# The order of loads and products in the modulation stage of an adaLN layer on eight cores

## Chip, cores and metric

One Trainium2 chip, one program on all 8 cores. There is no exchange between the cores: each computes the output of its own 64 latent tokens, and for this every core computes keys, gates and norms of all 768 tokens itself. The metric is device time in microseconds of the slowest core, median of 3 runs. Before the change it is 454.69 us.

## Reference

A layer of a hybrid backbone: 512 latent tokens `x` and 256 context tokens `ctx`, width 1024, one adaLN modulation for each of the two groups.

```
mod   = silu(c) @ w_mod + b_mod                 # shift, scale, gate; the same with c_ctx for the context
h     = rms(x) * gain * (1 + scale) + shift     # hc the same from ctx
f, b  = h @ W_f, h @ W_b                        # gate logits of two scans, 8 heads of 128 each, 768 tokens
k, v, i, q, hq, zA, zH, g = h @ W_...           # the other projections
o_a   = differential attention(q, k, v);  o_h = two-directional gated scan(hq, f, b, i)
y     = (gA * (norm(o_a) * silu(zA) @ w_ba) + gH * (norm(o_h) * silu(zH) @ w_bh)) @ w_out
x     = x + gate * y
```

## The kernel before

Everything is float32; where precision matters a matmul is done as three, with each operand split into a high and a low half (`mm3`, L484 to L486: high x high, high x low, low x high). 128 partitions hold a block of 128 of the 1024 channels (`KB` = 8 blocks); the tokens are 6 tiles of 128 (`TILES`). Weights come in units of 1 MB (256 columns) or 0.5 MB (one head of gate f or b), in the order of the list `UNITS`, by one loop on the SyncE queue (L454 to L464). Each unit goes to a buffer (`RAW`), and ahead of its load SP waits until the last user of this buffer is done (`released`). So SP's waits also hold back every load behind them.

The stage that is changed is the first. In it:

- **Token path.** Three loads bring two tiles each (`tokens_load`). ScalarE squares them and sums the rows (`squares`, L975), GpSimd makes the inverse root (L1611, L1612), the tile is scaled in place (`x_scale`: even tiles on ScalarE, L998, odd ones on VectorE, L1309), TensorE transposes it (`x_transposes`, L639, into PSUM banks 0 and 1 or 5 and 6), and a copy takes it to `xnT` (`xT_copy`: tiles 0 to 3 on VectorE, L1314, tiles 4 and 5 on ScalarE, L980).
- **Modulation path.** `w_mod`'s shift and scale come in 8 units `MOD[0]` to `MOD[7]`, in four pairs. For each, TensorE computes a product in strips (`mod_product`, L543, 16 matmuls), ScalarE copies it (`prod_copy`, L967), TensorE joins the strips (`mod_join`, L559, 4 matmuls), and after a pair VectorE makes shift and scale of two channel blocks from it (`mod_finish`, L1292 to L1296, semaphore `mod_final`).
- **h.** For channel block k, ScalarE applies shift and scale (`modulate(k)`, L991 and L992; it needs all six tiles and `mod_final` of its pair), VectorE splits it into halves (`h_parts(k)`, L1301 and L1303), GpSimd copies the own tokens.
- **Gate blocks.** Gate weights are split by ScalarE (`split_hi`, L956) and VectorE (`split_lo`, L1261) into one of three buffers `wgate`. `gate_f_block(h, k)` is 3 matmuls of 512 tokens for one channel block, `gate_b_block` 3 of 512 and 3 of 256. The first heads' blocks (`first_f`, `first_b`) are written among the last modulation products, since channel block k can be used as soon as h's block k is there. ScalarE then takes the logits through a sigmoid (`gate_copy_f`, L1039, and `gate_copy_b`, L1045). Head 0's f logits lie in bank 0, b's in banks 1 and 2.

Behind this stage follow head 1's gates, the units of `hq` and `q` (`own_product`, L491), the other heads, the keys, attention, scans and the tail. In each engine's program the order is written out by hand, so that an instruction waits for all that is ahead of it on its engine. For gates, `SPLIT_AFTER` says after which step the next weights are split: b1's after f0's copy, into the buffer that f0 had. f1's weights are split last in the stage, as its buffer `wgate[2]` shares its place with `wraw_spare`, the buffer of modulation unit 7.

The order of TensorE in the stage: product 0, transposes 0 and 1, product 1, transposes 2 and 3, product 2, transposes 4 and 5, products 3 to 5, with each join among the next product; then f0's blocks 0 to 2, product 6, f0 3, b0 0, join 6, product 7, b0 1, join 7, and the rest of f0 and b0. The order of the loads: tokens 0, unit 0, tokens 1, unit 1, tokens 2, units 2 to 5, f0, b0, units 6 and 7, f1, b1, tables, then `hq`.

## Time and profile before

| | |
|---|---|
| median of 3 runs | 454.69 us (454.52 to 455.5) |
| the profiled execution | 454.47 us |
| its span on the slowest core (core 1) | 452.6 us; the other cores 449.6 to 452.1 us |
| TensorE busy | 421.9 us, 93% of the span |
| VectorE, ScalarE, GpSimd busy | 213.3, 153.1, 69.7 us |
| HBM read | 75.88 MB, 168 GB/s over the span |
| mean DMA rate, slices 2 to 5 of 40 (11 to 57 us) | 331 to 343 GB/s |

All times of the trace are from the start of the span on the named core. A row of the timeline has: start, length (from the first to the end of the last where there are several), engine, line, operation, output <- inputs, shapes, count, and in brackets the idle time of the engine before it and what ended it. "PEclk" is the clock of TensorE that was granted, as a share of 2.4 GHz: 1.00 is 2.4 and 0.50 is 1.2 GHz.

### The profile page before, as it was taken

How to read it: one execution, taken by the hardware profiler on the slowest of the kernel's cores; microseconds unless marked ns; L12 is line 12 of the kernel's file. 1: busy time of each engine (PE TensorE's matmuls, PEld its weight loads, DVE VectorE, ACT ScalarE, POOL GpSimd, SP SyncE). 2: the span in 40 equal slices, each digit the busy share in tenths (PEclk: the TensorE clock that was granted, in tenths of full speed). 3: DMA queues.
4: the chain of work that ended last, by engine and by line, in shares of the span. 5: the costliest groups of instructions: out<-in, count | busy, mean ns of one | idle time of the engine just before them, and what ended most of it. 6: DMA issues, size and time to landing. Idle time of an engine off the chain costs nothing.

```text
span 452.6 us, 7589 instructions; the slowest of 8 cores (449.6 to 452.6 us)
## 1 busy us (share of the span) xinstructions
PE 421.9 (93%) x2780; PEld 327.0 (72%) x2780; DVE 213.3 (47%) x432; ACT 153.1 (34%) x276; POOL 69.7 (15%) x89
## 2 busy tenths in 40 slices
PE   0774999999999999999999999998999999999997
PEld 0543688378787776778988988986877777787654
DVE  1426478527544777555367445337565841000022
ACT  3457252314221432122065243124664663110120
POOL 0102000000000010010338756133500000100010
PEclk9967799999999999999999999999999999999999
DMA  7999942796244350831705521022004048974494
GB/s 229 331 343 340 336 152 94 230 326 234 105 154 162 139 188 0 239 133 39 242 1 188 188 94 65 29 94 93 1 1 184 4 185 238 331 291 140 145 297 187
DMA packets 12739, 76.62 MB, mean 169 GB/s; under 512 B 1376, under 2 KB 1952, under 8 KB 5024
## 3 DMA queue, kind: packets, MB, share of 16 engines
q1 hardware_dynamic: 12704, 76.15, 49.7%
q8 instruction: 22, 0.36, 0.3%
q14 instruction: 13, 0.11, 0.1%
HBM read 75.88 MB, written 0.26 MB: 168 GB/s over the span
## 4 chain that ended last, share of the span: by engine, by line
PE 90%; DMA 5%; DVE 2%; issue 1%; ACT 1%; SPq 1%; POOL 0%; DVEq 0%; ACTq 0%; POOLq 0%
PE PS L484 19%; PE PS L485 18%; PE PS L486 18%; PE PS L491 14%; DMA wraw<-w_units 5%; PE PS L807 3%; PE PS L760 2%; PE PS L629 2%; PE PS L628 2%; PE PS L717 2%; PE PS L778 2%; PE PS L543 1%; PE PS L704 1%; PE PS L787 1%; PE PS L639 1%
## 5 line engine op out<-in xcount | busy, mean ns | idle before, releaser
L484 PE MATMUL PS<-hT,wgate 128*128 128x512 f32 (+1 forms) x192 | 71.1, 370 | 2.7 <-DVE wgate L1261 2.7
L485 PE MATMUL PS<-hT,wgate 128*128 128x512 f32 (+1 forms) x192 | 68.9, 359 | 0.0
L486 PE MATMUL PS<-hT,wgate 128*128 128x512 f32 (+1 forms) x192 | 68.7, 358 | 0.0
L484 PE MATMUL PS<-wkey,hT 128*128 128x256 f32 x192 | 55.4, 288 | 0.0
L486 PE MATMUL PS<-wkey,hT 128*128 128x256 f32 x192 | 54.3, 283 | 0.0
L485 PE MATMUL PS<-wkey,hT 128*128 128x256 f32 x192 | 54.3, 283 | 0.0
L484 PEld LDWEIGHTS PS<-hT,wgate 128*128 128x128 f32 x192 | 36.7, 191 | 12.8 <-issue 7.7
L485 PEld LDWEIGHTS PS<-hT,wgate 128*128 128x128 f32 x192 | 36.7, 191 | 5.5 <-issue 0.5
L486 PEld LDWEIGHTS PS<-hT,wgate 128*128 128x128 f32 x192 | 36.7, 191 | 5.5
L484 PEld LDWEIGHTS PS<-wkey,hT 128*128 128x128 f32 x192 | 36.8, 192 | 1.3 <-issue 0.8
L485 PEld LDWEIGHTS PS<-wkey,hT 128*128 128x128 f32 x192 | 36.8, 192 | 0.0
L486 PEld LDWEIGHTS PS<-wkey,hT 128*128 128x128 f32 x192 | 36.8, 192 | 0.0
L1428 DVE TENSOR_REDUCE ssn<-raw 128x8 f32<-128x512 f32 x12 | 8.2, 686 | 44.9 <-ACT raw L1102 44.9
L1101 ACT ACTIVATE raw<-PS 128x512 f32<-128x512 f32 x12 | 7.2, 598 | 58.8 <-PE PS L486 45.6
L491 PE MATMUL PS<-wraw,hown 128*64 128x512 f32 x104 | 24.9, 603 | 0.0
L1612 POOL TENSOR_TENSOR rrn<-rrn,mhalf 128x8 f32<-128x8 f32 x12 | 22.3, 1855 | 2.1 <-POOL rrn L1611 0.5
L1261 DVE TENSOR_TENSOR wgate<-wraw,wgate 128x1024 fp32r<-128x1024 f32 x11 | 13.5, 1227 | 17.7 <-ACT wgate L956 17.7
L543 PE MATMUL PS<-wraw,cond 128*32 128x256 f32 x48 | 5.0, 512 | 17.7 <-DMA wraw<-w_units 17.7
L491 PE MATMUL PS<-wraw_side,hown 128*64 128x512 f32 x88 | 20.9, 602 | 0.0
L484 PE MATMUL PS<-ATh,hk 128*128 128x512 f32 x48 | 20.4, 425 | 0.0
L484 PE MATMUL PS<-wTh,hk 128*128 128x512 f32 x48 | 19.6, 408 | 0.2 <-issue 0.2
L485 PE MATMUL PS<-ATl,hk 128*128 128x512 f32 x48 | 19.1, 398 | 0.0
(233 smaller groups left out, 777.7 us busy)
## 6 DMA issues: line engine op xcount, KB each, us to landing
wraw<-w_units SPq DMA_DIRECT2D x32, 1024.0 KB, 9.3
wraw_side<-w_units SPq DMA_DIRECT2D x14, 1024.0 KB, 10.3
wraw_summed<-w_units SPq DMA_DIRECT2D x4, 1024.0 KB, 14.8
wraw<-w_f SPq DMA_DIRECT2D x7, 512.0 KB, 7.4
xt<-tokens SPq DMA_DIRECT2D x3, 1024.0 KB, 12.9
wraw_more<-w_units SPq DMA_DIRECT2D x3, 1024.0 KB, 11.6
wraw<-w_b SPq DMA_DIRECT2D x4, 512.0 KB, 7.7
wraw_side<-w_b SPq DMA_DIRECT2D x4, 512.0 KB, 10.1
```

The lines of the kernel that those rows point to most:

```text
L484: mm(dst, xh, yh, start=first, stop=False)
L485: mm(dst, xh, yl, start=False, stop=False)
L486: return mm(dst, xl, yh, start=False, stop=last)
L491: done = mm(dst[tile_rows(a), :], stationary, token_columns(raw, a), start=(k == first), stop=(k == last))
L543: last = mm(ps[3 + o % 2][strip, 0:UC], cond[:, k, :], wraw[RAW[n]][:, k, :], start=(k < STRIPS), stop=(k >= KB - STRIPS))
L628: mm(dst, kf[:, s, f_at[t]], qdec[:, s, 0, :], start=True, stop=False)
L629: last = mm(dst, kb[:, s, b_at[t]], qdec[:, s, 1, :], start=t not in f_at, stop=True)
L717: last = mm(ps[5][0:TOK, t], mixK[:, t], mixQ[:, t], start=True, stop=True)
L760: last = nc.tensor.transpose(two(b)[:, k * P:(k + 1) * P], src, ident)
L807: done = mm(dst[tile_rows(a), jj * P:(jj + 1) * P], sums[:, k, h * TOK:(h + 1) * TOK], quarter(n, kk)[:, h * P:(h + 1) * P], start=(k == 0 ...
L1261: v.tensor_tensor(s[:, 1, :, 0:w], raw_unit(n), s[:, 0, :, 0:w].bitcast(F32), ALU.subtract).then_inc(lo_ready, 1)
L1612: g.tensor_tensor(dst, dst, mhalf[:, 0:dst.shape[-1]], ALU.pow).then_inc(done, 1)
```

## The change

Loads: tokens 0 and 1 go first, then unit 0, tokens 2, units 1 to 3; f0 and b0 come ahead of unit 4 and f1 ahead of unit 6. Unit 7 gets the buffer `wraw_top` over the first two token tiles, so its load waits for their transposes, and `wraw_spare` goes.

Scaling of all six tiles is on VectorE. Of the transposed tiles ScalarE copies 0, 1 and 5, VectorE 2, 3 and 4. TensorE transposes tiles 0 and 1 ahead of product 0, the others among products 0 to 2. Three gates (f0, b0, f1) have blocks among the modulation blocks, and f1's logits lie in bank 6 (`F_OUT`). ScalarE and VectorE have their lists ordered to match; f1's weights are split behind `modulate(4)` and `h_parts(4)`.

```diff
--- before.py
+++ after.py
@@ -121,7 +121,7 @@
...
         UNITS.append(("k", KEY_UNIT_AFTER.index(_s)))
-for _s, _ahead in ((("f", 0), MOD[6]), (("b", 0), MOD[6]), (("f", 2), ("q", 0)), (("b", 2), ("q", 2)), (("f", 3), ("q", 2)),
+for _s, _ahead in ((("f", 0), MOD[4]), (("b", 0), MOD[4]), (("f", 1), MOD[6]), (("f", 2), ("q", 0)), (("b", 2), ("q", 2)), (("f", 3), ("q", 2)),
                    (("b", HEADS - 1), ("gA", 0))):
@@ -145,7 +145,7 @@
...
-SIDE, MORE, SPARE, SCANS, KEYS, TOPS, SUMMED = 3, 6, 7, 8, 9, 10, 11
+SIDE, MORE, SCANS, KEYS, TOPS, SUMMED = 3, 6, 7, 8, 9, 10
 BUFFERS = SUMMED + 4
@@ -155,7 +155,7 @@
...
     if _unit in MOD:
-        RAW.append(MOD.index(_unit))
+        RAW.append(TOPS if _unit == MOD[7] else MOD.index(_unit))
     elif _unit in LATE:
@@ -172,6 +172,7 @@
...
 MOD_OUT = (7, 2, 7, 5)
+F_OUT = {1: 6}
 SCAN_OUT, ATT_OUT, TURNED, WBH_OUT, WBA_OUT, MT_OUT, WO_OUT = 2, (3, 4), (5, 5, 7), 6, (2, 0), (3, 5), (1, 4)
@@ -287,7 +288,7 @@
...
         ATl = place("ATl", [P, TILES, HO], F32R, offset=A0)
-        wraw += [place("wraw_more", [P, KB, UC], offset=A0 + 4096), place("wraw_spare", [P, KB, UC], offset=X + 16384),
+        wraw += [place("wraw_more", [P, KB, UC], offset=A0 + 4096),
                  place("wraw_scan", [P, KB, UC], offset=scans), place("wraw_key", [P, KB, UC], offset=scans + 8192)]
@@ -338,8 +339,8 @@
...
         ssx_ready, rrx_ready = sem("ssx_ready"), sem("rrx_ready")
-        even_scaled, odd_scaled = sem("even_scaled"), sem("odd_scaled")
-        xT_ready, xT_copied, xT_last, h_ready = sem("xT_ready"), sem("xT_copied"), sem("xT_last"), sem("h_ready")
+        x_scaled = sem("x_scaled")
+        xT_ready, xT_dve, xT_act, h_ready = sem("xT_ready"), sem("xT_dve"), sem("xT_act"), sem("h_ready")
         h_hi, h_lo, own_ready = sem("h_hi"), sem("h_lo"), sem("own_ready")
@@ -450,12 +451,15 @@
...
+            tokens_load(0)
             for n in range(len(UNITS)):
-                if n < TILES // 2:
-                    tokens_load(n)
+                if n < TILES // 2 - 1:
+                    tokens_load(n + 1)
                 before = BEFORE[n]
...
                     released(sp, before)
+                if UNITS[n] == MOD[7]:
+                    sp.wait_ge(xT_ready, 2)
                 if UNITS[n] in LATE:
@@ -553,7 +557,7 @@
...
                 elif pair == 3:
-                    pe.wait_ge(xT_last, 2)
+                    pe.wait_ge(xT_act, 3)
                 for cb in range(2):
@@ -565,18 +569,18 @@
...
                 w = split_buffer(split_index("f", h))
-                last = mm3(ps[0].rearrange("p (a b) -> p a b", b=TC), w[:, 0, k, 0:P], w[:, 1, k, 0:P],
+                last = mm3(ps[F_OUT.get(h, 0)].rearrange("p (a b) -> p a b", b=TC), w[:, 0, k, 0:P], w[:, 1, k, 0:P],
                            toks(0), toks(1), k == 0, k == KB - 1)
...
-            def first_f(*ks):
+            def first_f(h, *ks):
...
                     if k == 0:
-                        lo_wait(pe, split_index("f", 0))
+                        lo_wait(pe, split_index("f", h))
                     h_wait(pe, k)
-                    gate_f_block(0, k)
+                    gate_f_block(h, k)
@@ -631,47 +635,55 @@
...
             def x_transposes(t):
-                pe.wait_ge(odd_scaled if t % 2 else even_scaled, t // 2 + 1)
+                pe.wait_ge(x_scaled, t + 1)
                 if t >= 2:
-                    pe.wait_ge(xT_copied, t - 1)
+                    pe.wait_ge(*((xT_act, t - 1) if t < 4 else (xT_dve, t - 3)))
                 b = 5 * (t % 2)
...
+            x_transposes(0)
+            x_transposes(1)
             pe.wait_ge(sc_ready, 1)
             mod_product(MOD[0][1])
-            x_transposes(0)
-            x_transposes(1)
-            mod_product(MOD[1][1], 0, 4)
-            mod_join(MOD[0][1])
-            mod_product(MOD[1][1], 4, KB)
             x_transposes(2)
             x_transposes(3)
-            mod_product(MOD[2][1], 0, 4)
+            mod_join(MOD[0][1])
+            mod_product(MOD[1][1])
+            x_transposes(4)
             mod_join(MOD[1][1])
-            mod_product(MOD[2][1], 4, KB)
-            x_transposes(4)
             x_transposes(5)
-            for o in range(3, 6):
-                mod_product(MOD[o][1], 0, 4)
-                mod_join(MOD[o - 1][1])
-                mod_product(MOD[o][1], 4, KB)
+            mod_product(MOD[2][1])
+            mod_product(MOD[3][1], 0, 4)
+            mod_join(MOD[2][1])
+            mod_product(MOD[3][1], 4, KB)
+            mod_join(MOD[3][1])
+            first_f(0, 0, 1, 2)
+            mod_product(MOD[4][1])
+            first_b(0, 1)
+            mod_join(MOD[4][1])
+            first_b(2)
+            mod_product(MOD[5][1])
+            first_f(0, 3)
             mod_join(MOD[5][1])
-            first_f(0, 1, 2)
+            first_b(3)
             mod_product(MOD[6][1])
-            first_f(3)
-            first_b(0)
+            first_f(1, 0, 1, 2, 3)
             mod_join(MOD[6][1])
             mod_product(MOD[7][1])
-            first_b(1)
+            first_f(0, 4)
             mod_join(MOD[7][1])
-            first_f(4, 5)
-            first_b(2, 3, 4, 5)
-            first_f(6)
+            first_b(4)
+            first_f(0, 5)
+            first_b(5)
+            first_f(1, 4, 5)
+            first_f(0, 6)
             first_b(6)
-            first_f(7)
+            first_f(0, 7)
+            first_f(1, 6)
             first_b(7)
+            first_f(1, 7)
@@ -720,7 +732,7 @@
...
                 if what == "f":
-                    if at[0] > 0:
+                    if at[0] > 1:
                         gate_f_logits(*at)
@@ -938,9 +950,7 @@
...
                 raw_wait(act, n)
-                if m == 2:
-                    released(act, index("mod", 7))
-                elif RING <= m < GATE_SPLITS:
+                if RING <= m < GATE_SPLITS:
                     split_wait(act, m - RING)
@@ -978,12 +988,12 @@
...
                 f(xnT[:, :, 0, t * P:(t + 1) * P], two(5 * (t % 2)).rearrange("p (k t) -> p k t", k=KB),
-                  ACT.Copy).then_inc(xT_last, 1)
+                  ACT.Copy).then_inc(xT_act, 1)
...
                 act.wait_ge(mod_final, k // 2 + 1)
-                act.wait_ge(xT_copied, 4)
-                act.wait_ge(xT_last, 2)
+                act.wait_ge(xT_dve, 3)
+                act.wait_ge(xT_act, 3)
                 if k >= 4:
@@ -992,38 +1002,31 @@
...
-            def x_scale(i):
-
-                act.wait_ge(rrx_ready, i + 1)
-                f(xt[:, 2 * i, :], xt[:, 2 * i, :], ACT.Copy, scale=rrx[:, 2 * i:2 * i + 1]).then_inc(even_scaled, 1)
-
             squares(0)
-            x_scale(0)
             squares(1)
+            xT_copy(0)
+            xT_copy(1)
             prod_copy(*MOD[0])
-            x_scale(1)
             squares(2)
             prod_copy(*MOD[1])
-            x_scale(2)
+            xT_copy(5)
+            modulate(0)
             prod_copy(*MOD[2])
-            xT_copy(4)
-            xT_copy(5)
+            modulate(1)
             prod_copy(*MOD[3])
-            modulate(0)
-            modulate(1)
+            split_hi(split_index("f", 0))
+            modulate(2)
+            split_hi(split_index("b", 0))
+            modulate(3)
             prod_copy(*MOD[4])
-            modulate(2)
             prod_copy(*MOD[5])
-            modulate(3)
-            split_hi(split_index("f", 0))
             modulate(4)
-            split_hi(split_index("b", 0))
+            split_hi(split_index("f", 1))
             modulate(5)
...
             modulate(7)
-            split_hi(split_index("f", 1))
@@ -1036,8 +1039,9 @@
...
                 act.wait_ge(f_ready, h + 1)
-                f(gate_k[:, 0, h * TOK:(h + 1) * TOK], ps[0][:, 0:TOK], ACT.Sigmoid, scale=-1.0)
-                f(kf[:, s, :], ps[0][:, TOK:512], ACT.Sigmoid, scale=-1.0).then_inc(f_copied, 1)
+                logits = ps[F_OUT.get(h, 0)]
+                f(gate_k[:, 0, h * TOK:(h + 1) * TOK], logits[:, 0:TOK], ACT.Sigmoid, scale=-1.0)
+                f(kf[:, s, :], logits[:, TOK:512], ACT.Sigmoid, scale=-1.0).then_inc(f_copied, 1)
@@ -1306,36 +1310,35 @@
...
                 dve.wait_ge(rrx_ready, i + 1)
-                v.tensor_scalar(xt[:, 2 * i + 1, :], xt[:, 2 * i + 1, :], rrx[:, 2 * i + 1:2 * i + 2], None,
-                                ALU.mult).then_inc(odd_scaled, 1)
+                for t in (2 * i, 2 * i + 1):
+                    v.tensor_scalar(xt[:, t, :], xt[:, t, :], rrx[:, t:t + 1], None, ALU.mult).then_inc(x_scaled, 1)
...
                 v.tensor_copy(xnT[:, :, 0, t * P:(t + 1) * P], two(5 * (t % 2)).rearrange("p (k t) -> p k t", k=KB)
-                              ).then_inc(xT_copied, 1)
+                              ).then_inc(xT_dve, 1)
             x_scale(0)
-            xT_copy(0)
-            xT_copy(1)
             x_scale(1)
             xT_copy(2)
+            xT_copy(3)
             x_scale(2)
-            xT_copy(3)
+            xT_copy(4)
             mod_finish(0)
             h_parts(0)
+            h_parts(1)
             mod_finish(1)
-            h_parts(1)
+            split_lo(split_index("f", 0))
             h_parts(2)
+            split_lo(split_index("b", 0))
+            h_parts(3)
             mod_finish(2)
-            split_lo(split_index("f", 0))
-            h_parts(3)
             h_parts(4)
-            split_lo(split_index("b", 0))
+            split_lo(split_index("f", 1))
             h_parts(5)
...
             h_parts(7)
-            split_lo(split_index("f", 1))
             h_wait(dve, KB - 1)
```

## Rows read from the trace of the kernel before

**Rows 1.** spans and granted clock of two of the eight cores

```profile
core 1: 452.6 us, clock 0.981
core 2: 449.6 us, clock 0.980
```

**Rows 2.** windows view of core 1: busy us per engine, PEclk, DMA share, GB/s

```profile
78.20:452.60 374.40, 367.32 (x2429) 285.91 (x2428) 173.94 (x348) 118.98 (x220) 62.16 (x70) 1.00 0.44 150
```

**Rows 3.** timeline of TensorE, first product of hq, cores 1 and 2

```profile
78.21 3.65 PE L491 MATMUL PS<-wraw_side,hown 128*64 128x512 f32 x16
...
75.28 3.65 PE L491 MATMUL PS<-wraw_side,hown 128*64 128x512 f32 x16
```

**Rows 4.** waits of TensorE on core 1: total us, times, longest

```profile
PE PS L543 <- DMA wraw<-w_units: 17.7, 3, 12.7
```

**Rows 5.** timeline of TensorE on core 1, first stage

```profile
18.91 0.64 PE L543 MATMUL PS<-wraw,cond 128*32 128x256 f32 x8 [1.58 <-DMA wraw<-w_units]
...
20.59 1.98 PE L639 MATMUL PS<-small,xt 128*128 128x128 f32 x16
...
33.73 1.07 PE L543 MATMUL PS<-wraw_side,cond 128*32 128x256 f32 x16
...
44.36 0.77 PE L484 MATMUL PS<-hT,wgate 128*128 128x512 f32 x1 [2.71 <-DVE wgate L1261]
...
48.47 1.94 PE L543 MATMUL PS<-wraw_more,cond 128*32 128x256 f32 x16
...
54.78 0.50 PE L559 MATMUL PS<-small,prod 128*128 128x2 f32 x4
...
62.51 0.40 PE L484 MATMUL PS<-hT,wgate 128*128 128x512 f32 x1
...
63.20 0.40 PE L484 MATMUL PS<-hT,wgate 128*128 128x512 f32 x1
...
64.27 0.47 PE L484 MATMUL PS<-hT,wgate 128*128 128x512 f32 x1
```

**Rows 6.** timeline of ScalarE on core 1

```profile
22.41 1.06 ACT L975 ACTIVATE sqx<-xt 128x1024 f32<-128x1024 f32 x1 [2.08 <-DMA xt<-tokens]
...
41.42 1.04 ACT L956 ACTIVATE wgate<-wraw 128x1024 fp32r<-128x1024 f32 x1
...
56.48 0.82 ACT L991 ACTIVATE htmp<-xnT,modT 128x512 f32<-128x512 f32 x1 [2.21 <-DVE modT L1296]
...
63.46 0.22 ACT L1039 ACTIVATE gate_k<-PS 128x64 f32<-128x64 f32 x1 [3.42 <-PE PS L486]
```

**Rows 7.** timeline of GpSimd on core 1

```profile
25.38 0.70 POOL L1612 TENSOR_TENSOR rrx<-rrx,mhalf 128x2 f32<-128x2 f32 x1
```

**Rows 8.** timeline of VectorE on core 1

```profile
12.82 0.75 DVE L1309 TENSOR_SCALAR xt<-xt,rrx 128x1024 f32<-128x1024 f32 x1 [7.75 <-POOL rrx L1612]
...
57.89 0.56 DVE L1301 CAST hT<-htmp 128x768 fp32r<-128x768 f32 x1 [1.72 <-ACT htmp L992]
...
61.00 1.22 DVE L1261 TENSOR_TENSOR wgate<-wraw,wgate 128x1024 fp32r<-128x1024 f32 x1
...
65.17 1.22 DVE L1261 TENSOR_TENSOR wgate<-wraw_side,wgate 128x1024 fp32r<-128x1024 f32 x1 [1.40 <-ACT wgate L956]
```

**Rows 9.** windows view of core 1 around the first gate block

```profile
36.70:40.00 3.30, 1.15 (x12) 0.68 (x12) 2.88 (x8) 2.15 (x6) 0.68 (x2) 1.00 1.01 343
40.20:44.36 4.16, 0.99 (x5) 0.96 (x5) 3.46 (x8) 3.37 (x6) 0.84 (x2) 0.50 0.99 326
44.36:50.20 5.84, 5.84 (x25) 3.38 (x25) 5.25 (x7) 2.34 (x4) 1.53 (x2) 0.50 1.01 328
```

**Rows 10.** timeline of SP's queue on core 1

```profile
21.63 0.60 SPq L464 DMA_DIRECT2D wraw_spare<-w_units  x1
```

**Rows 11.** DMA view of core 1: last, us from issue to landing

```profile
wraw_spare<-w_units SPq DMA_DIRECT2D x1, 1024.0 KB, 21.7
```

**Rows 12.** windows view of core 2 ahead of its first gate block

```profile
32.60:42.60 10.00, 4.35 (x28) 2.32 (x25) 5.79 (x15) 5.31 (x9) 1.32 (x3) 0.50 1.00 330
```

## Prediction

> **What bounds the kernel now.** I read the cores first, then the waits of TensorE, then the start of the kernel in order of time, and last the clock. The span of the slowest core (core 1) is 452.6 us, that of the fastest 449.6 [rows 1]. The window view splits core 1's span at 78.2: behind it TensorE is busy for 367.3 of 374.4 us at clock 1.00 [rows 2]. 78.2 is where the product of `hq`'s unit 0 (L491) begins; on core 2 the same product begins at 75.28 [rows 3], 2.9 us earlier, and core 2's span is 3.0 us shorter. On each of the two, 374.3 to 374.4 us follow. So the span is the time at which that product starts, plus 374.4; the other cores start it between these two ends (8 in all, mean 76.5). The change is to be judged by one number: when does `hq` 0 start? Around the span the profiled execution has 1.87 us (454.47 less 452.6), and it lies 0.2 us under the median of 454.69.
>
> Ahead of `hq` 0 there are two stretches. From 44.36 on TensorE never waits: blocks of the gates f0 and b0, with the last two modulation products between them, then f1 and b1. Ahead of 44.36 it mostly waits: 17.7 us for modulation units [rows 4], and last 2.7 us for the low half of f0's weights [rows 5]. Only the first stretch has slack to give, and what is moved out of the second must find room in it.
>
> **The head of the stage.** Loads land in the order of issue, so a swap of two loads of 1 MB is a swap of two landing times. Modulation unit 1 landed at 18.9 [rows 5], token pair 2 at 22.4 [rows 6]. Tokens first: pair 2 takes 18.9, unit 1 takes 22.4. From pair 2's landing to its roots on GpSimd were 3.7 us (22.41 to 25.38 + 0.70) [rows 6, 7]; ScalarE has to copy product 0 first now, so 0.5 more: roots at 23.1. VectorE scales two tiles in 0.75 us each [rows 8] (the first part of ScalarE's work goes away here, but VectorE does two in series for one): 24.6. Transposes 4 and 5 (1 us each at full clock, by two tiles in 1.98 [rows 5]) with a join between them: 27.2; the copy of tile 5 on ScalarE 1.0: 28.3. Unit 1 landed at 22.4, product 1.07, join 0.5 and the finish on VectorE 0.8 are done by 27. So `modulate(0)` starts at 28.3 to 28.8. Then in series: `modulate` 1.4 (56.48 on ScalarE to 57.89 on VectorE [rows 6, 8]), two `h_parts` 3.1 (57.89 to 61.00) and a hand-over for the second 0.1, `mod_finish(1)` 0.8 (join 7 ends at 55.28, `modulate(6)` starts at 56.48: 1.2 [rows 5, 6], of which 0.4 are hand-overs), f0's low half 1.22 [rows 8] and 0.25 to TensorE: 28.5 + 1.4 + 3.2 + 0.8 + 1.2 + 0.3 = **35.4**, 35.5 taken. f0's load isn't late: it is now 7.6 MB into the stream, which is about 30 us. Before, the first f0 block ran at 44.36 on core 1 and at about 42.9 on a mean core (76.5 less the 33.6 that follow). Term a: **-7.4 us**.
>
> **What moves in.** In the old order products 4 and 5 and their joins were done ahead of the first block; now they stand among the blocks, where TensorE is dense. A product takes 1.07 and a join 0.5 at full clock [rows 5]. Term b: 2 x 1.57 = **+3.1 us**. The transposes at the head and the third gate's blocks move, but their amount is unchanged: a block of f is 0.69 (62.51 to 63.20), one of b 1.07 (63.20 to 64.27) [rows 5], f1's 8 blocks were dense before and still are. That its bank is 6 costs nothing: the copies of odd tiles are long over.
>
> **The new wait.** TensorE's new order is f0 0-2, product 4, b0 0-1, join 4, b0 2, product 5, f0 3, join 5, b0 3, product 6, f1 0-3. At full clock this is to join 5: 2.1 + 1.07 + 2.1 + 0.5 + 1.07 + 1.07 + 0.7 + 0.5 = 9.1 us. The clock is not full: on core 1 TensorE worked for 1.15 us between 36.7 and 40, the clock was 0.50 from 40.2 on, and it stayed at 0.50 through the first 5.8 us of dense blocks [rows 9]; the product in it took 1.94 for 1.07 [rows 5]. at that ratio (0.55) 5.8 us hold only 3.2 us of work; 2.6 to 2.7 are lost. The new start is preceded by the same sparse work (two products and two joins between 29 and 35), so I take the same 2.7, which old and new order then share. Join 5 ends at 35.5 + 9.1 + 2.7 = 47.3. Now f1's first block: its low half (L1261) stands on VectorE behind `mod_finish(2)` and `h_parts(4)`, its high half (L956) on ScalarE behind `modulate(4)`, and this needs `mod_final` 3, so join 5. In series from join 5: finish and hand-overs 1.2, modulate 1.4, `h_parts` 1.6 with the high half's 1.04 beside it on ScalarE, low half 1.1 from start to the end of its write, 0.2 to TensorE [rows 5, 6, 8]: 47.3 + 5.5 = 52.8. TensorE has b0 3 and product 6 to do, 2.1 us, until 49.4. Term c: it stands still for **3.4 us**, with everything queued behind it: join 6, product 7, and with them h6 and h7. In the old order f1 was split after all this and nobody waited for it. Units 6 and 7 are no cover: they land near 42 and 45 (unit 7 was issued at 21.63 [rows 10] and landed 21.7 later [rows 11], at 43.3, and it has the 0.5 MB of f1 ahead of it now), so they are there and lie idle.
>
> **The clock after it.** On core 1 the clock fell behind the sparse stretch from 36.7 to 40, and at the dense restart the full clock was back only after 5.8 us [rows 9]. To stand still from 49.4 to 52.8 should do this once more. Term d: **+2.7 us**, with ends 0 (the clock stays) and +3.2 (one microsecond longer at half clock).
> The Trainium skill ("TensorE: Matmul & The Clock Gate", section "HAM oscillation — how this bites in real kernels") has it that waits between bursts of matmuls cost the restart anew each time, as every burst then starts cold; by that rule term d is 2.7, without it 0, and the row of the first restart agrees with the rule.
>
> **The hand-over to b1.** b1's weights are split into the buffer of f0, so after f0's last block. From that block's end to b1's low half it took 3.0 us (63.46 on ScalarE to 65.17 + 1.22 on VectorE) [rows 6, 8]; 5.5 us of f1 hid it. Now f1's blocks are mostly done ahead of it, and only f1 6, b0 7, f1 7 follow f0 7: 2.4 us. With 0.3 to TensorE, term e: **+0.9 us**.
>
> SP: b0 and units 4 and 5 are now queued behind SP's wait for product 1, at about 24; units 2, 3 and f0 (2.5 MB) are still under way then and last until 31, so no gap: 0. Unit 7 waits for two transposes that are over at 17: 0. VectorE ends this stage some 4 us later against TensorE's order (b1's split, then the decays), but it had 2.8 us of idle time before the query gate and more later; I put it at 0, with +1 as the bound.
>
> **Sum.** -7.4 + 3.1 + 3.4 + 2.7 + 0.9 = +2.7 for a mean core. The slowest core lay 1.7 above the mean; what makes this spread (how the clock falls on each core's work) stays, so the slowest core moves as the mean does: 454.47 + 2.7 = 457.2, and **457.0** taken, since the clock's term is nearer its upper end than its lower.
>
> **Rivals.** *The clock stays up (faster).* One mechanism, TensorE's clock in two places: if the denser transposes and products at the head keep it at 1.00 into the first f0 blocks, 2.7 is gained against the old order, join 5 comes that much earlier, and if the 3.4 us of standing still don't bring it down, term d is 0. Sum -7.4 - 2.7 + 3.1 + 3.4 + 0.9 = -2.7: **451.8**. It needs both; with d = 0 alone the sum is 0.0. Against it: core 2 lay at 0.50 for the whole 10 us ahead of its first block too [rows 12]. Chance 0.14, with what lies between as far as 453.5.
> *The head start is eaten exactly (no change).* The clock holds through the stand-still, or the slowest core, which lost most to the clock before, gains 1.5 more than the mean: **454.6**, chance 0.20.
> *Two low stretches run into one (slower still).* If the clock is at 0.50 from 35 to 58, another 3 us are lost: **460**, chance 0.10. The forecast (455.6 to 459.5) keeps 0.56.
> *Not what it says:* if f1 were split ahead of join 5 by the scheduling of the engines, c and d vanish; but the engines run their lists in order, so this is excluded.
>
> **Numbers.** About 0.2% (0.9 us) is what a measurement of this kernel can tell from no change. Range: from half way to the first rival, 453.0, to 459.8. Faster 0.14, within 0.2% 0.20, slower 0.66.
>
> **What would show it.** In the profile of the changed kernel: `modulate(0)` near 28.5 and the first f0 block near 35.5 (a); a wait of L484 for DVE's wgate of about 3.4 us near 50, with ScalarE's L956 for f1 right behind a modulate (c); clock 0.50 in the windows behind it (d); a second wait of L484 of about 0.9 near 70 (e); `hq` 0 at 81 on the slowest core; and 374 us behind it. It is wrong if the wait at 50 is under 2 us, or if the windows from 50 to 58 show 1.00.

## The result and the profile after

The changed kernel takes 457.07 us in the median of 9 runs, beside 454.73 for the kernel before in 9 runs of its own. In some runs of most kernels here a die takes 15 us or more longer at a lower clock; ratios and tables leave these runs out, and without the one among the nine the changed kernel's median is 456.87. The ratio is 1.0035, 95% interval 1.0022 to 1.0048: slower by 0.35%, or by 1.0 to 2.2 us. The medians of all runs lie 2.3 us apart, those that count 2.1.

The profiled execution took 457.08 us. Its slowest core is now core 0. Four of the eight spans, which answer to [rows 1]:

```profile
core 0: 455.3 us, clock 0.981
core 1: 451.6 us, clock 0.988
core 2: 453.6 us, clock 0.989
core 3: 451.6 us, clock 0.988
```

The waits of TensorE on core 0 (in all, times, longest; line numbers of this kernel, L488 is the first matmul of `mm3`, L643 the transposes, L547 the modulation product) answer to [rows 4]:

```profile
PE PS L643 <- DVE xt L1314: 15.5, 2, 14.2
PE PS L488 <- DVE wgate L1265: 6.6, 3, 3.5
PE PS L547 <- DMA wraw<-w_units: 1.5, 1, 1.5
```

The wait for modulation units has shrunk from 17.7 to 1.5 us, and L643's 15.5 us are mostly the time until the first tile is there. In place of them stand three waits for a low half of gate weights. The timeline of TensorE shows where, beside [rows 5]:

```profile
37.37 0.77 PE L488 MATMUL PS<-hT,wgate 128*128 128x512 f32 x1 [2.31 <-DVE wgate L1265]
...
54.63 0.47 PE L488 MATMUL PS<-hT,wgate 128*128 128x512 f32 x1 [3.46 <-DVE wgate L1265]
...
72.29 0.47 PE L488 MATMUL PS<-hT,wgate 128*128 128x512 f32 x1 [0.86 <-DVE wgate L1265]
```

The first f0 block starts at 37.37 on this core, f1's first block at 54.63 after standing still for 3.46 us, b1's at 72.29 after 0.86. The two waits behind the first block have this size on all eight cores (3.46 to 3.47, 0.85 to 0.87). What ends the long one is seen on core 1, in the timelines of ScalarE and then of VectorE:

```profile
44.39 0.39 ACT L977 ACTIVATE prod<-PS 128x256 f32<-128x256 f32 x1 [4.40 <-PE PS L547]
46.80 0.81 ACT L1001 ACTIVATE htmp<-xnT,modT 128x512 f32<-128x512 f32 x1 [2.03 <-DVE modT L1300]
47.52 0.58 ACT L1002 ACTIVATE htmp<-xnT,modT 128x256 f32<-128x256 f32 x1
48.01 1.04 ACT L966 ACTIVATE wgate<-wraw 128x1024 fp32r<-128x1024 f32 x1
```

```profile
45.71 0.16 DVE L1296 TENSOR_TENSOR modT<-PS,small 128x4 f32<-128x4 f32 x1 [6.62 <-PE PS L563]
...
48.21 0.56 DVE L1305 CAST hT<-htmp 128x768 fp32r<-128x768 f32 x1 [1.72 <-ACT htmp L1002]
48.88 0.96 DVE L1307 TENSOR_TENSOR hT<-htmp,hT 128x768 fp32r<-128x768 f32 x1
49.75 1.22 DVE L1265 TENSOR_TENSOR wgate<-wraw,wgate 128x1024 fp32r<-128x1024 f32 x1
```

Product 5's copy is at 44.39. Join 5 ends at 45.6, VectorE's finish follows (45.71), and ScalarE, which had nothing else to do for 2.03 us, starts `modulate(4)` at 46.80. Only behind it, at 48.01, comes the high half of f1 (L966), behind `h_parts(4)` at 49.75 its low half (L1265), and at 51.23 TensorE's block. f1's load isn't what it waits for: in e9 below, where nothing stands ahead of it, the same high half starts at 41.18 on core 1, when the load has landed. TensorE in this stretch, and `hq` 0, which answers to [rows 3]:

```profile
46.69 1.07 PE L547 MATMUL PS<-wraw_more,cond 128*32 128x256 f32 x16
51.23 0.47 PE L488 MATMUL PS<-hT,wgate 128*128 128x512 f32 x1 [3.47 <-DVE wgate L1265]
...
52.35 0.63 PE L488 MATMUL PS<-hT,wgate 128*128 128x512 f32 x1
...
55.40 0.39 PE L490 MATMUL PS<-hT,wgate 128*128 128x512 f32 x1
...
77.39 3.65 PE L495 MATMUL PS<-wraw_side,hown 128*64 128x512 f32 x16
```

A matmul of 512 columns takes 0.63 us at 52.35 and 0.39 at 55.40. The windows of core 1 (busy us per engine, then PEclk, DMA share and GB/s, as in [rows 9]) give the clock of it:

```profile
31.40:37.60 6.20, 3.90 (x11) 3.24 (x12) 4.68 (x10) 4.12 (x6) 1.31 (x2) 0.50 0.98 304
38.10:51.20 13.10, 9.66 (x85) 6.41 (x84) 4.41 (x9) 4.49 (x8) 1.31 (x2) 1.00 1.01 320
51.90:54.70 2.80, 2.80 (x8) 2.20 (x7) 0.64 (x1) 0.00 (x0) 0.00 (x0) 0.50 0.96 342
55.20:68.90 13.70, 12.73 (x76) 9.62 (x74) 6.62 (x20) 6.06 (x14) 1.12 (x2) 1.00 0.62 212
```

0.50 ahead of and into f0's first blocks, 1.00 in the stretch that ends with the stand-still, 0.50 for 3.4 us behind it, then 1.00. Each of the eight cores has this second low stretch, 3.2 to 3.5 us long.

What decides is `hq` 0's start, read from each core's timeline (mean of 8 cores, lowest and highest):

| | first f0 block | `hq` 0 | from `hq` 0 to the end of the span |
|---|---|---|---|
| before | 42.98 (42.04 to 44.36) | 76.51 (75.28 to 78.21) | 374.2 to 374.5 |
| changed | 35.16 (33.80 to 37.37) | 78.25 (77.14 to 80.79) | 374.2 to 375.9 |

The head of the stage gained 7.8 us on a mean core, and between the first block and `hq` 0 9.6 us were given back (43.1 in place of 33.5). What TensorE did in between, on core 1 before and after (busy time second, number of matmuls in brackets):

```profile
44.36:78.21 33.85, 33.85 (x184) 26.92 (x184) 23.09 (x51) 11.19 (x21) 2.64 (x4) 0.91 0.60 204
34.56:77.39 42.83, 38.40 (x224) 29.32 (x224) 23.02 (x51) 14.23 (x27) 3.75 (x6) 0.92 0.75 251
```

It stands still for 4.4 us where it never did before. The other 4.6 us are work: two more products and joins (40 matmuls), and more time at half clock.

One profile is one execution. Profiled twice, one and the same kernel (e1 and e9 below) had its mean first block at 34.70 and 35.26 and `hq` 0 at 73.05 and 73.28. Half a microsecond between two profiles' means is therefore no difference.

### The profile page after: what moved, and what is told of

It is laid out like the page before. It is cut to its first block, busy times and chain, and to the rows that moved or that the text cites. A ratio compares the mean times of both kernels' runs of the same rounds, so it can differ in the third digit from the quotient of the medians.

```text
span 455.3 us, 7594 instructions; the slowest of 8 cores (451.6 to 455.3 us)
## 1 busy us (share of the span) xinstructions
PE 423.3 (93%) x2780; PEld 327.7 (72%) x2780; DVE 214.7 (47%) x434; ACT 151.0 (33%) x274; POOL 70.0 (15%) x89
## 4 chain that ended last, share of the span: by engine, by line
PE 88%; DMA 4%; DVE 3%; ACT 2%; issue 2%; POOL 0%; SPq 0%; ACTq 0%; DVEq 0%; POOLq 0%
PE PS L488 19%; PE PS L489 18%; PE PS L490 18%; PE PS L495 14%; DMA xt<-tokens 4%; PE PS L819 3%; PE PS L772 2%; PE PS L633 2%; PE PS L632 2%; PE PS L729 2%; PE PS L790 2%; PE PS L716 1%; PE PS L799 1%; PE PS L643 1%; DVE wgate L1265 1%
## 5 line engine op out<-in xcount | busy, mean ns | idle before, releaser
L488 PE MATMUL PS<-hT,wgate 128*128 128x512 f32 (+1 forms) x192 | 72.1, 376 | 6.7 <-DVE wgate L1265 6.6
L490 PE MATMUL PS<-hT,wgate 128*128 128x512 f32 (+1 forms) x192 | 69.6, 363 | 0.0
L489 PE MATMUL PS<-hT,wgate 128*128 128x512 f32 (+1 forms) x192 | 69.6, 363 | 0.0
L488 PE MATMUL PS<-wkey,hT 128*128 128x256 f32 x192 | 55.5, 289 | 0.0
L488 PEld LDWEIGHTS PS<-hT,wgate 128*128 128x128 f32 x192 | 37.0, 193 | 18.0 <-issue 13.0
L488 PEld LDWEIGHTS PS<-wkey,hT 128*128 128x128 f32 x192 | 36.8, 192 | 1.3 <-issue 0.8
L495 PE MATMUL PS<-wraw,hown 128*64 128x512 f32 x104 | 24.9, 603 | 0.0
L643 PE MATMUL PS<-small,xt 128*128 128x128 f32 x48 | 9.5, 374 | 15.5 <-DVE xt L1314 15.5
L1265 DVE TENSOR_TENSOR wgate<-wraw,wgate 128x1024 fp32r<-128x1024 f32 x11 | 13.5, 1223 | 17.4 <-ACT wgate L966 17.4
L495 PE MATMUL PS<-wraw_side,hown 128*64 128x512 f32 x88 | 20.8, 602 | 0.0
L488 PE MATMUL PS<-ATh,hk 128*128 128x512 f32 x48 | 20.4, 425 | 0.0
L643 PEld LDWEIGHTS PS<-small,xt 128*128 128x128 f32 x48 | 8.3, 201 | 16.3 <-issue 16.3
L488 PE MATMUL PS<-wTh,hk 128*128 128x512 f32 x48 | 19.6, 408 | 0.1
```

Source lines behind the costliest of these rows:

```text
L488: mm(dst, xh, yh, start=first, stop=False)
L489: mm(dst, xh, yl, start=False, stop=False)
L490: return mm(dst, xl, yh, start=False, stop=last)
L495: done = mm(dst[tile_rows(a), :], stationary, token_columns(raw, a), start=(k == first), stop=(k == last))
L643: last = nc.tensor.transpose(two(b)[:, k * P:(k + 1) * P], xt[:, t, k * P:(k + 1) * P], ident)
L1265: v.tensor_tensor(s[:, 1, :, 0:w], raw_unit(n), s[:, 0, :, 0:w].bitcast(F32), ALU.subtract).then_inc(lo_ready, 1)
```

## The experiments

All ratios are against the kernel before, run beside the other, with the 95% interval. The table sums up; each run follows. "Mean" is over the 8 cores of the run's profile.

| run | first f0 block, mean | `hq` 0, mean | time, lowest to highest | ratio |
|---|---|---|---|---|
| changed | 35.16 | 78.25 | 456.36 to 458.06 | 1.0035 (1.0022 to 1.0048) |
| e1, split ahead | 34.70 | 73.05 | 450.99 to 453.31 | 0.9936 (0.9902 to 0.9969) |
| e9, the same again | 35.26 | 73.28 | 451.57 to 452.45 | 0.9937 (0.9922 to 0.9952) |
| e2, wait filled | 34.85 | 76.40 | 454.47 to 455.61 | 0.9993 (0.9976 to 1.0010) |
| e3, tokens first only | 42.50 | 75.67 | 453.32, one run | none |
| e4, modulation ahead of f1 | 35.02 | 78.33 | 456.23 to 457.10 | 1.0035 (0.9983 to 1.0087) |
| e7, two gates | 35.42 | 76.70 | 452.70 to 455.09 | 0.9982 (0.9964 to 1.0000) |
| e6, even tiles on ScalarE | 36.34 | 79.38 | 457.51 to 459.43 | 1.0079 (1.0055 to 1.0103) |
| e5, e1 + squares ahead | 35.07 | 73.56 | 450.37 to 451.56 | 0.9918 (0.9896 to 0.9940) |
| e8, e5 + tail | 33.94 | 72.07 | 450.35 to 452.00 | 0.9914 (0.9891 to 0.9937) |

My theory: the split of f1's weights stands behind `modulate(4)` in the lists of ScalarE and VectorE and so behind join 5; TensorE stands still for it, then works at half clock. Rivals: the units that land later, the work that was moved among the blocks, and a low clock that has nothing to do with standing still.

**e1: f1's split taken out of the shadow of join 5.**

```diff
@@ ScalarE
             prod_copy(*MOD[4])
+            split_hi(split_index("f", 1))
             prod_copy(*MOD[5])
             modulate(4)
-            split_hi(split_index("f", 1))
@@ VectorE
+            split_lo(split_index("f", 1))
             mod_finish(2)
             h_parts(4)
-            split_lo(split_index("f", 1))
```

> The changed kernel with f1's weights split earlier: on ScalarE between the copies of products 4 and 5, on VectorE ahead of mod_finish(2). Nothing else moves. Theory (the wait): in the changed kernel TensorE stands still for 3.46 us ahead of f1's first block because f1's halves stand behind modulate(4), which needs join 5; its clock then is at 0.50 for 3.4 us more. With the split ahead, f1's low half is ready near 43, before TensorE asks for it at 48 to 49: the wait goes (-3.4), the low stretch behind it goes (-1.5), so hq 0 starts near 73.2 on a mean core, 5 us earlier, and the time is 451.5 to 452.5, faster than both kernels. Rival 1 (late modulation units): units 6 and 7 now land 1.5 us later, and TensorE only waits for them in place of f1: a new wait of 2 to 3 us for wraw_more or wraw_top near 45 to 48, and the time stays over 455. Rival 2 (moved work): the loss is that of the products among the blocks and not of the wait; then the time falls by less than 1 us.

Measured: ratio 0.9936, `hq` 0 at 73.05 on a mean core, 5.2 us ahead of the changed kernel; 73.2 had been expected. The interval is wide, so the same kernel was run again.

> The same kernel as e1_split_early, for a narrower interval and a profile in which no die is disturbed. Theory: hq 0 starts at 73.0 on a mean core (TensorE waits once for f1's weights in no place, once 0.86 us for b1's), time 451 to 452, ratio to before 0.992 to 0.995. Rival (what e1 showed on its undisturbed cores came from the disturbance): over 454.

Ratio 0.9937 (0.9922 to 0.9952), median 452.16 us, `hq` 0 at 73.28, 5.0 us ahead of the changed kernel. On its core 1, VectorE, the windows and TensorE's waits:

```profile
42.34 1.23 DVE L1265 TENSOR_TENSOR wgate<-wraw,wgate 128x1024 fp32r<-128x1024 f32 x1 [2.89 <-ACT wgate L966]
46.41 0.16 DVE L1296 TENSOR_TENSOR modT<-PS,small 128x4 f32<-128x4 f32 x1 [2.84 <-PE PS L563]
```

```profile
42.00:48.00 6.00, 6.00 (x55) 4.31 (x57) 1.79 (x5) 1.13 (x3) 0.00 (x0) 1.00 0.99 312
48.00:56.00 8.00, 8.00 (x61) 5.87 (x50) 3.55 (x8) 3.31 (x7) 1.11 (x2) 1.00 1.00 327
```

```profile
PE PS L488 <- DVE wgate L1265: 3.2, 2, 2.3
```

f1's low half starts at 42.34, ahead of the finish at 46.41. TensorE is busy for all of 42 to 56 at clock 1.00, and L488's waits are the 2.3 us ahead of the first block and the 0.9 ahead of b1. So both the stand-still and the low clock are gone, and no wait for units 6 and 7 has come in their place: the first rival falls. The second falls too: the moved products are still among the blocks (what they cost comes below), and the time is 0.6% under that of the kernel before. This one edit, two instructions moved, turns the change from a loss into a gain.

**e2: the wait kept, the idleness filled.** Product 6 is done three more times into the free bank 4, where TensorE stood still.

```diff
             mod_product(MOD[6][1])
+            for _ in range(3):
+                for k in range(KB):
+                    strip = slice(STRIP * (k % STRIPS), STRIP * (k % STRIPS + 1))
+                    mm(ps[4][strip, 0:UC], cond[:, k, :], wraw[RAW[index("mod", MOD[6][1])]][:, k, :],
+                       start=(k < STRIPS), stop=(k >= KB - STRIPS))
             first_f(1, 0, 1, 2, 3)
```

> The changed kernel with product 6 done three more times (48 matmuls, 3.2 us at full clock) into the free bank 4 between product 6 and f1's blocks, so that TensorE works where it stood still; the extra results are overwritten by product 7. The same amount of waiting for f1's weights stays, only the idleness goes. If the low clock behind the wait comes from the idleness: no stretch of 0.50 between 51 and 56, hq 0 starts 1.5 us earlier (76.7 on a mean core), time 455.5. Rival (the clock falls for another reason, such as the heavy blocks that follow): the stretch of 0.50 stays and the time is 457 or more.

`hq` 0 at 76.40, 1.85 us ahead of the changed kernel, by work that nobody needs. The windows of core 1 around it:

```profile
47.00:51.00 4.00, 4.00 (x63) 2.62 (x66) 1.85 (x6) 2.79 (x4) 0.63 (x1) 1.00 0.98 324
51.00:54.60 3.60, 2.73 (x25) 1.84 (x18) 2.84 (x4) 0.92 (x3) 0.68 (x1) 1.00 1.03 346
54.60:58.00 3.40, 3.40 (x30) 2.26 (x29) 0.00 (x0) 0.39 (x1) 0.00 (x0) 1.00 1.00 345
```

The clock is 1.00 in all three, TensorE works 2.73 of the 3.6 us around the wait, of which 0.87 us are left, and f1's blocks run at full speed. So in this kernel the low clock follows from standing still. Its price is read best from f1's first block to `hq` 0, which leaves out the head, where two executions differ. On core 1 of e2:

```profile
52.63 0.47 PE L488 MATMUL PS<-hT,wgate 128*128 128x512 f32 x1 [0.88 <-DVE wgate L1270]
...
77.22 3.65 PE L495 MATMUL PS<-wraw_side,hown 128*64 128x512 f32 x16
```

These are 24.59 us, and 24.55 to 24.60 on the eight cores; in the changed kernel they are 26.12 to 26.18. So the low clock costs 1.6 us, apart from the 3.46 of the wait itself. The other 0.25 of the 1.85 lies ahead of f1's block and isn't the filling's: e2's first f0 block stood 0.3 earlier. Wait and clock make 5.1, beside 5.2 for e1 and 5.0 for e9.

**e4: modulation work ahead of f1's blocks on TensorE.**

```diff
-            first_f(1, 0, 1, 2, 3)
             mod_join(MOD[6][1])
             mod_product(MOD[7][1])
             first_f(0, 4)
             mod_join(MOD[7][1])
+            first_f(1, 0, 1, 2, 3)
```

> The changed kernel with join 6, product 7, f0's block 4 and join 7 ahead of f1's blocks 0 to 3 on TensorE; ScalarE and VectorE as in the changed kernel. Theory: the wait for f1's low half is the same event in time (near 52), but TensorE has some 2.7 us of work to fill it with, except that f0's block 4 needs h4 (near 51). The wait shrinks or splits in two; as it isn't filled, gain 0.5 us, 456.5 (455.5 to 457.3). Rival (h6 and h7 are what is late, and the changed kernel loses because join 7 stands behind f1): join 7 comes 5 us earlier and the time falls by more than 2 us.

No gain: `hq` 0 at 78.33. Core 0's waits of TensorE from 44 to 80:

```profile
PE PS L563 <- ACT prod L977: 3.0, 1, 3.0
PE PS L488 <- DVE wgate L1265: 0.9, 1, 0.9
```

The wait for f1 is gone and there is one of 3.0 us for the copy of product 6 (L977) ahead of join 6, which I hadn't foreseen. That copy stands in ScalarE's list behind `modulate(4)`, f1's high half and `modulate(5)`, so it is late by the same event, join 5. The rival (join 7 sooner, more than 2 us gained) falls. The shorter wait gained nothing for a second reason: the low clock behind it lasted 3.2 to 3.5 us on four cores, as in the changed kernel, but 6.6 to 6.8 on cores 0, 3, 4 and 7. On core 0:

```profile
53.30:59.80 6.50, 6.50 (x18) 5.25 (x19) 2.32 (x8) 2.99 (x6) 1.12 (x2) 0.50 0.98 338
```

So another order on TensorE moved the wait to another instruction and took only 0.45 us off it, as ScalarE's list still holds both behind the same join.

**e7: the third gate taken back out of the modulation blocks.** f1's blocks follow f0's and b0's, its weights are split last.

```diff
@@ TensorE
-            first_f(1, 0, 1, 2, 3)
...
-            first_f(1, 4, 5)
...
-            first_f(1, 6)
             first_b(7)
-            first_f(1, 7)
+            first_f(1, 0, 1, 2, 3, 4, 5, 6, 7)
@@ ScalarE
-            split_hi(split_index("f", 1))
             modulate(5)
...
             modulate(7)
+            split_hi(split_index("f", 1))
@@ VectorE: split_lo of f1 from behind h_parts(4) to behind h_parts(7)
```

> The changed kernel without the third gate among the modulation blocks: f1's 8 blocks are done in one go behind f0's and b0's last ones, and its weights are split last in the stage, as before the change; loads, buffers and the bank 6 stay. Theory: with nobody asking for f1 near 50 the wait of 3.46 us and the low clock behind it go, but then TensorE has to wait for join 7 and for h6 and h7 with less work to fill in; hq 0 near 76.1 on a mean core (78.25 in the changed kernel, 76.5 before), time 454.5 to 455.5. Rival (the third gate's blocks are what gives the changed kernel its cover, without them waits for modulation units 6 and 7 come in): hq 0 at 78 or more.

`hq` 0 at 76.70, ratio 0.9982 (0.9964 to 1.0000): 1.6 us better than with the third gate as the change has it (76.1 had been expected), no different from the kernel before. The rival, 78 or more, falls. Core 4's waits of TensorE from 30 to 80:

```profile
PE PS L563 <- ACT prod L974: 3.1, 2, 2.1
PE PS L488 <- DVE wgate L1262: 2.3, 1, 2.3
PE PS L488 <- DVE hT L1304: 1.5, 1, 1.5
```

The wait for f1 is gone, and in its place come 2.1 us for product copies ahead of a join and 1.5 for h6 (`hT`). The clock stayed at 1.00 behind the 2.06 us of this wait on six of the eight cores and fell on cores 5 and 7, so not every wait brings it down. These waits are what a third gate's blocks can fill, and in e1 do: by `hq` 0, e1 and e9 are 3.4 to 3.7 us ahead of e7. So the third gate is worth something only with its weights split in time.

**e3: one part alone, the order of the token loads, in the kernel before.**

```diff
+            tokens_load(0)
             for n in range(len(UNITS)):
-                if n < TILES // 2:
-                    tokens_load(n)
+                if n < TILES // 2 - 1:
+                    tokens_load(n + 1)
```

> The kernel before with one part of the change alone: token pair 1 ahead of modulation unit 0 and pair 2 ahead of unit 1; orders of the engines untouched. Theory: the second token pair and the third come one slot earlier, the modulation units one slot later; modulate(0) starts some 1 to 1.5 us earlier than the 32.9 of before's mean core, but the first f0 block still waits for join 5, so it moves by about 1 us: hq 0 near 75.5 on a mean core, time 453.0 to 454.5. Rival (the order of loads alone gives the head start of 7.7 us that the changed kernel shows): the first f0 block starts near 35, and the time is under 450. Rival 2 (it harms): unit 1's product is late, the time is over 455.

`hq` 0 at 75.67 on a mean core, 0.8 us ahead of before; there is a single time, 453.32 us, and no ratio, so the verdict rests on the profile. TensorE on core 1:

```profile
43.01 0.77 PE L485 MATMUL PS<-hT,wgate 128*128 128x512 f32 x1 [2.70 <-DVE wgate L1262]
```

The first f0 block still stands at 43.01, behind the same 2.7 us wait for f0's low half, as this is split behind the finish that needs join 5. So the first rival falls: of the 7.8 us of head start the order of token loads alone gives 0.5 (42.98 to 42.50), which is no more than two profiles of one kernel differ by. Of the rest some 1.2 us are the scaling's (e6). What remains comes with f0 ahead of unit 4 and with lists that no longer put f0's split behind join 5; these were not taken apart.

**e6: one part undone, the even tiles scaled on ScalarE again.**

```diff
@@ ScalarE
             squares(0)
+            x_scale(0)
             squares(1)
             xT_copy(0)
+            x_scale(1)
             xT_copy(1)
             prod_copy(*MOD[0])
             squares(2)
             prod_copy(*MOD[1])
+            x_scale(2)
             xT_copy(5)
@@ VectorE
-                for t in (2 * i, 2 * i + 1):
+                for t in (2 * i + 1,):
```

> The changed kernel with one part undone: the even tiles are scaled on ScalarE (1.15 us) beside the odd ones on VectorE (0.75), as before. Theory: ScalarE then has three more instructions in its list ahead of squares 1 and 2 and of the copies, and each waits for GpSimd's roots with the squares of the next pair queued behind it: modulate(0) starts 1 to 1.7 us later (near 30), the first f0 block near 36.7, hq 0 near 79.7, time 458 to 459. Rival (scaling side by side is quicker for the pair by 0.3 us, and nothing else hangs on it): modulate(0) unchanged or 0.3 earlier, time 456.5 to 457.

458.62 us, ratio 1.0079; `hq` 0 at 79.38, 1.1 us later. Core 3's ScalarE in e6, and then the same core in the changed kernel:

```profile
12.87 1.15 ACT L1008 ACTIVATE xt<-xt,rrx 128x1024 f32<-128x1024 f32 x1 [1.39 <-POOL rrx L1623]
13.92 1.04 ACT L985 ACTIVATE sqx<-xt 128x1024 f32<-128x1024 f32 x1
...
29.72 0.81 ACT L1001 ACTIVATE htmp<-xnT,modT 128x512 f32<-128x512 f32 x1
```

```profile
11.72 1.06 ACT L985 ACTIVATE sqx<-xt 128x1024 f32<-128x1024 f32 x1 [0.95 <-DMA xt<-tokens]
...
27.04 0.82 ACT L1001 ACTIVATE htmp<-xnT,modT 128x512 f32<-128x512 f32 x1
```

In e6 the squares of pair 1 start at 13.92, behind the scaling that waited for GpSimd's root; in the changed kernel at 11.72, when the tokens had landed. `modulate(0)` follows at 29.72 against 27.04 (mean of 8 cores: 29.57 against 27.89), the first f0 block on the mean 1.2 us later. So putting the scaling on VectorE is a real gain of this change, about 1.1 us of `hq` 0's start; the two ratios' intervals lie apart. In e6's profile some 2 us more were lost far behind the stage, on four cores whose clock was 0.81 near the end; e8 and e9 have that too, without this edit.

**e5 and e8: a better version.** e5 is e1 with pair 2's squares ahead of product 0's copy; e8 has the last blocks in another order besides.

```diff
@@ e5, ScalarE
+            squares(2)
             prod_copy(*MOD[0])
-            squares(2)
@@ e8, TensorE
             first_f(0, 6)
-            first_b(6)
-            first_f(0, 7)
             first_f(1, 6)
+            first_f(0, 7)
+            first_b(6)
             first_b(7)
             first_f(1, 7)
```

> The changed kernel with f1's split ahead (as in e1_split_early) and, on ScalarE, the squares of token pair 2 ahead of the copy of product 0. Theory: in e1 the head of the stage is bound by the token path: pair 2 lands at 18.9 to 20, its squares begin behind product 0's copy. Taken ahead, they begin up to 0.7 us earlier, modulate(0) and the first f0 block follow: hq 0 near 72.2 on a mean core (73.05 in e1), time 450 to 451.5. Rival (pair 2 lands later than product 0's copy ends, so that the order of the two makes no difference): as e1, hq 0 at 73.0.

> As e5_split_early_squares, with the last blocks on TensorE in the order f0 6, f1 6, f0 7, b0 6, b0 7, f1 7. f0's last block is then followed by 2.8 us of blocks and not by 2.4. Theory (b1's low half is 3.3 us behind f0's last block): the wait of 0.86 us for b1's weights shrinks to 0.5 or less if f0 7 doesn't have to wait for h7 in its new place; hq 0 0.1 to 0.4 earlier than in e5. Rival (h7 isn't there yet): a new wait ahead of f0 7 of the same size, no gain.

Ratios 0.9918 and 0.9914. Both intervals overlap e9's. e5's `hq` 0 was at 73.56, not at 72.2 as expected, and its first block lay at 35.07, no earlier than e1's and e9's (34.70, 35.26); in e8, with the same head, it lay at 33.94. So the gain of the squares isn't shown. In e8 the wait ahead of b1 shrank from 0.86 to 0.5, and its releaser is now the copy of b0's logits (core 4):

```profile
PE PS L488 <- ACT kb L1050: 0.5, 1, 0.5
```

That part went as expected in size, with another wait behind it. e8 is the fastest kernel of the study by its median (450.81), 0.9% under the one before; that it beats e1 and e9 by more than chance is not settled.

## Why the prediction came out as it did

Forecast 457.0, measured 457.07, slower as forecast. The mechanism was right: the head start, the new wait, the low clock behind it and the wait for b1 are all there. Two terms of the sum were mis-sized, b and d, by about a microsecond each and in opposite directions, and two things were put at nothing that are not: a shorter low clock at the head, and waits behind the stage. That the number fits to 0.1 us is luck: the forecast was 2.5 us over the profiled execution of before, and the ratio's interval allows 1.0 to 2.2.

- *a, the head start, -7.4*: -7.8, first block at 35.16 for 35.5. `modulate(0)` began at 27.9 on a mean core, 0.6 early. But not all that follows was in series on VectorE as I had it. On cores 1, 2, 5 and 6 VectorE then waited 0.8 to 1.1 us for join 3, whose product had waited for its load. On core 1:

```profile
28.52 0.64 PE L547 MATMUL PS<-wraw_side,cond 128*32 128x256 f32 x8 [1.47 <-DMA wraw_side<-w_units]
```

- *b, products and joins among the blocks, +3.1*: mis-sized, about +4.2. No run isolates it; this is what is left of the 9.6 us between first block and `hq` 0 when 3.5 (c), 1.6 (d) and 0.9 (e) are taken off and 0.6 is put back for the low stretch of the head (its own point below). I had added up the products and joins alone. Where the microsecond on top arises was not taken apart. Some of it is at the seams: on core 1 behind the product at 43.13 the first matmul of the block takes 0.34 us to the next one, others 0.23.
- *c, the new wait, 3.4*: 3.46 on every core, ended by the instructions named. e1 takes it away.
- *d, the clock behind it, +2.7*: mis-sized. It fell as forecast, but the full clock was back after 3.2 to 3.5 us and not after 5.8; e2 prices it at 1.6. I had taken the length of the one dense restart of core 1 before. e4, with 6.6 to 6.8 us on four cores, shows that the longer one was possible too.
- *The low stretch into f0's first blocks, the same before and after*: missed. The full clock was back 5.3 us behind the first block before (mean of 8) and 4.0 us in the changed kernel. At half clock a matmul of 512 columns starts every 0.43 us and not every 0.23, so 1.3 us less of it are worth an estimated 0.6.
- *e, the hand-over to b1, +0.9*: 0.86 on every core.
- *The sum for a mean core, +2.7*: +1.74 (76.51 to 78.25), that is -7.8 + 4.2 + 3.5 + 1.6 + 0.9 - 0.6 but for rounding.
- *`hq` 0 plus 374.4 is the span*: held on core 0 (374.5), missed on three. On cores 2, 4 and 6 0.5 to 1.5 us came on top; there TensorE waited 0.5, 0.2 and 1.0 us for weights of own products (L495), for which it never waited before. On the mean of 8 this adds 0.4, and 1.74 + 0.4 is the 2.1 between the medians. In e6, e8 and e9 2 us and more came on top on two or four cores, and there it is the clock of TensorE, 0.81 for some 13 to 15 us up to the last work of TensorE. Core 0 of e8:

```profile
434.00:448.00 14.00, 11.24 (x82) 6.48 (x82) 2.55 (x6) 0.77 (x2) 0.00 (x0) 0.81 0.38 126
```

- *The slowest core keeps its distance of 1.7*: held over the runs, though not in the profile. In the eight runs that count the slowest core's span was 1.0 to 2.3 us over the mean of its eight cores, 1.6 on average, and it was core 0, 2, 5, 6 or 7 by turns; for the kernel before it was 1.7 on average of the 33 runs beside the experiments. The profiled execution is the one with 2.3 (2.5 by `hq` 0). The windows of core 0, over its last transposes, its first f0 blocks, and f1's:

```profile
25.20:31.70 6.50, 6.50 (x44) 4.79 (x43) 1.91 (x6) 2.11 (x3) 0.00 (x0) 0.50 1.01 312
...
37.37:42.00 4.63, 4.63 (x17) 3.08 (x21) 4.12 (x5) 2.23 (x4) 1.32 (x2) 0.50 1.01 338
...
55.80:59.00 3.20, 3.20 (x9) 2.44 (x9) 0.14 (x1) 0.00 (x0) 0.00 (x0) 0.50 0.94 315
```

The low clock of the head came at 25.2 here, on the transposes of tiles 4 and 5, and again at f0's start, where core 1 had only the second. Core 0's first block was 2.2 us behind the mean.

The stated range, 453.0 to 459.8, also held the rival of no change (454.6), so the number alone would have tested little; the waits and the clock did. The rival "the clock stays up" did not come about (0.50 behind the wait on all cores). e2 is the kernel that it described for d = 0 alone: ratio 0.9993, where I had put a sum of 0.0. The Trainium skill's rule ("TensorE: Matmul & The Clock Gate", "HAM oscillation — how this bites in real kernels"), that waits between bursts of matmuls make each burst start cold, agrees with the after trace, where the clock was 0.50 behind the 3.46 us on all cores, and with e2. Behind e7's wait of 2.06 us the burst started cold on two cores of eight only.

## What to carry to other kernels

When a consumer is moved forward, move the work that prepares it on every engine, and look at what each in-order list holds ahead of it: here one split that stood behind an unrelated join turned a gain of 0.6% into a loss of 0.35%. A wait on TensorE can cost more than its length: 3.46 us of standing still cost 5.1 with the restart, while 2.06 us in e7 left the clock up on most cores. When several cores run without meeting, a single profile's slowest core is partly chance: compare means over the cores, and the spread over several runs.

## Not expected

Work that nobody needs made the kernel faster: 48 extra matmuls in the wait took 1.6 us off the way to `hq` 0, by keeping the clock at 1.00. And e4: the wait moved from one consumer (L488, for wgate) to another (L563, for prod) at almost the same length, 3.46 and 3.0 us, since both hung on one list of ScalarE; and the shorter wait had the longer restart on half the cores.
